# Stick-breaking log terms split into high and low fp32r parts, for single-pass products with constant matrices

## The edit

The masked `sp_l` of a pair is rounded to fp32r by ScalarE (`l_high`), and VectorE computes the rest (`l_low`). GpSimd makes fp32r copies of the two constant matrices once. In `sb_after` each fp32 product becomes two fp32r products, one for each part. In each iteration ScalarE's rounding stands behind the first two weight quarters of the next unit, VectorE's subtraction behind the first three. VectorE no longer waits for the previous pair's sign products before it writes `sp_l`; ScalarE waits for them before it writes `l_high`.

```diff
+        after_split = nc.alloc_sbuf_tensor_at("after_split", [P, 2, P], F32R, offset=kTm_at).ap()
+        l_high, l_low = (nc.alloc_sbuf_tensor_at(f"l_split{i}", [P, 2, 384], F32R,
+                                                 offset=after_at + 4 * 768 * i).ap() for i in range(2))
...
@@ TensorE, sb_after(p), for each head hh of the pair
-                    pe.wait_ge(l_masked, h + 1)
-                    ntri, nones = cst[:, C_NTRI:C_NTRI + P], cst[:, C_NONE:C_NONE + P]
-                    pe.matmul(zb[:, 0:T], ntri, sp_l[:, hh, 0:T], start=False, stop=False,
-                              skip_group_check=True)
-                    pe.matmul(zb[:, P:T], nones, sp_l[:, hh, T:T + P], start=False, stop=False,
-                              skip_group_check=True)
-                    pe.matmul(zb[:, T:T + P], ntri, sp_l[:, hh, T:T + P], start=False, stop=True,
-                              skip_group_check=True).then_inc(after_full, 1)
+                    if h == 0:
+                        pe.wait_ge(signs_ready, 1)
+                    pe.wait_ge(l_split, p + 1)
+                    for part in (l_high, l_low):
+                        pe.matmul(zb[:, 0:T], after_split[:, 0, :], part[:, hh, 0:T], start=False,
+                                  stop=False, skip_group_check=True)
+                        pe.matmul(zb[:, T:T + P], after_split[:, 0, :], part[:, hh, T:T + P],
+                                  start=False, stop=False, skip_group_check=True)
+                    for part in (l_high, l_low):
+                        i = pe.matmul(zb[:, P:T], after_split[:, 1, :], part[:, hh, T:T + P],
+                                      start=False, stop=part is l_low, skip_group_check=True)
+                    i.then_inc(after_full, 1)
@@ ScalarE
             for n in range(U_UPS):
                 high_of_unit(n + 1, (0, 1))
+                if 3 <= n < 7:
+                    act_e.wait_ge(l_masked, 2 * (n - 2))
+                    if n > 3:
+                        act_e.wait_ge(after_full, 2 * (n - 3))
+                    act_e.activation(fold(l_high), fold(sp_l), ACT.Copy).then_inc(l_rounded, 1)
@@ GpSimd
+            pool.wait_ge(sq_ready, 2)
+            pool.tensor_copy(after_split[:, 0, :], cst[:, C_NTRI:C_NTRI + P])
+            pool.tensor_copy(after_split[:, 1, :], cst[:, C_NONE:C_NONE + P]).then_inc(signs_ready, 1)
@@ VectorE
             for n in range(U_UPS):
                 low_of_unit(n + 1, (0, 1, 2))
+                if 3 <= n < 7:
+                    dve.wait_ge(l_rounded, n - 2)
+                    dve.tensor_tensor(fold(l_low), fold(sp_l), f32(fold(l_high)),
+                                      ALU.subtract).then_inc(l_split, 1)
...
                         dve.wait_ge(soft_ready, h + 1)
-                        if n > 2:
-                            dve.wait_ge(after_full, h - 1)
                         dve.scalar_tensor_tensor(sp_l[:, hh, :], bank[2 + 2 * ((n - 2) % 2) + hh][:, 0:384],
                                                  0.0, sp_t[:, hh, :], ALU.max, ALU.add).then_inc(l_ready, 1)
```

More of the change, by code:

```diff
@@ L154, in layer @@
         esel = nc.alloc_sbuf_tensor_at("esel", [P, 4, P], F32R, offset=kTm_at + 4 * 3 * HALF).ap()
+        after_at = -(-nc.sbuf_base // 32) * 32 + 4 * 3840
         scr = sb("scr", [P, 5632])
+        after_split = nc.alloc_sbuf_tensor_at("after_split", [P, 2, P], F32R, offset=kTm_at).ap()
+        l_high, l_low = (nc.alloc_sbuf_tensor_at(f"l_split{i}", [P, 2, 384], F32R,
+                                                 offset=after_at + 4 * 768 * i).ap() for i in range(2))
         wr = sb("wr", [P, KC, E])
@@ L276, in layer @@
         dve_step, act_step, filler_ready = sem("dve_step"), sem("act_step"), sem("filler_ready")
-        mask_ready = sem("mask_ready")
+        mask_ready, signs_ready = sem("mask_ready"), sem("signs_ready")
+        l_rounded, l_split = sem("l_rounded"), sem("l_split")
         xn0_ready, ang_ready, rope_ready = sem("xn0_ready"), sem("ang_ready"), sem("rope_ready")
```

## What the kernel has to compute

```python
def stick_breaking_attention(q, k, v):
    """A[t,s] = sigmoid(z_ts) * prod_{s<j<t} (1 - sigmoid(z_tj)), s < t; o_t = sum_s A[t,s] v_s."""
    ...
        z = jnp.einsum('bhqd,bhkd->bhqk', qb, k, preferred_element_type=jnp.float32) * scale
        mask = key_pos[None, :] < q_pos[:, None]
        log_rem = jnp.where(mask, jax.nn.log_sigmoid(-z), 0.0)
        after = lax.cumsum(log_rem, axis=log_rem.ndim - 1, reverse=True) - log_rem
        w = jnp.where(mask, jnp.exp(jax.nn.log_sigmoid(z) + after), 0.0)
        return jnp.einsum('bhqk,bhkd->bhqd', w.astype(v.dtype), v)
```

## Baseline

| | before |
|---|---|
| time, median of 3 runs | 1260.36 us (1260.17 to 1260.52) |
| profiled execution: its own time | 1258.33 us |
| profiled execution: span | 1256.6 us |
| TensorE matmul busy | 1212.8 us (97%) |
| VectorE busy | 426.8 us (34%) |
| ScalarE busy | 290.7 us (23%) |
| chain that ended last | PE 68%, DMA 27%, DVE 2%, ACT 1% |
| stretch 64.5 to 111.5 us: PE, DVE, ACT busy | 47.0, 29.7, 41.5 us of 47.0 |
| granted TensorE clock there | 1.00 |

### Profiler output for the unedited kernel

The page is one execution under the profiler, slowest core; times in us unless marked ns, Lnnn a source line. Parts: engine busy times, 40 slices in busy tenths (PEclk is TensorE's granted clock), DMA queues, the critical chain, the costliest instruction groups (busy, mean ns, idle before and its releaser), DMA issues.

```text
span 1256.6 us, 15217 instructions
## 1 busy us (share of the span) xinstructions
PE 1212.8 (97%) x6150; PEld 592.0 (47%) x6150; DVE 426.8 (34%) x777; ACT 290.7 (23%) x475; POOL 19.9 (2%) x27
## 2 busy tenths in 40 slices
PE   8999999999999999999999999999999999999996
PEld 8989998988533333333333333333333333332332
DVE  6656557655322222222222222222222222222223
ACT  6796464554310000100100001100010000000002
POOL 0011002000000000000000000000000000000000
PEclk9999999999999999999999999999999999999999
DMA  9553443865799999999999999999999999999994
GB/s 332 172 182 127 150 181 134 296 265 202 294 430 408 428 428 428 426 428 429 428 428 429 428 430 428 429 429 427 428 430 427 429 430 427 429 430 426 428 428 209
DMA packets 56313, 455.98 MB, mean 363 GB/s; under 512 B 5073, under 2 KB 9553, under 8 KB 31697
## 3 DMA queue, kind: packets, MB, share of 16 engines
q1 hardware_dynamic: 56272, 455.41, 88.0%
HBM read 453.30 MB, written 1.05 MB: 362 GB/s over the span
## 4 chain that ended last, share of the span: by engine, by line
PE 68%; DMA 27%; DVE 2%; SPq 1%; ACT 1%; issue 0%; DVEq 0%
DMA ring<-in_w_gate_up 25%; PE bank L898 23%; PE bank L924 12%; PE bank L494 6%; PE bank L496 6%; PE bank L495 6%; PE bank L842 3%; PE bank L859 3%; PE bank L852 1%; DMA ring<-in_w_down 1%; PE bank L871 1%; PE bank L888 1%; DMA ring<-in_w_in 1%; PE bank L914 1%; DVE ring_split L1306 1%; SPq L353 0%
## 5 line engine op out<-in xcount | busy, mean ns | idle before, releaser
L898 PE MATMUL bank<-ring,scr 128*64 128x512 f32 x2048 | 457.1, 596 | 23.3 <-DMA ring<-in_w_gate_up 21.4
L898 PEld LDWEIGHTS bank<-ring,scr 128*64 128x64 f32 x2048 | 139.8, 137 | 321.6 <-issue 259.3
L924 PE MATMUL bank<-ring,scr 128*64 128x512 f32 x1008 | 230.2, 598 | 2.2 <-DMA ring<-in_w_down 2.0
L1677 DVE TENSOR_TENSOR xs<-bank,xs 128x512 f32<-128x512 f32 x128 | 82.4, 686 | 357.3 <-PE bank L859 357.3
L1209 ACT ACTIVATE scr<-scr 128x512 f32<-128x512 f32 x32 | 20.2, 632 | 562.8 <-DVE scr L1700 562.8
L924 PEld LDWEIGHTS bank<-ring,scr 128*64 128x64 f32 x1008 | 67.0, 136 | 123.0 <-issue 116.3
L1306 DVE TENSOR_TENSOR ring_split<-ring,ring_split 128x1024 fp32r<-128x1024 f32 x88 | 106.4, 1222 | 48.0 <-ACT ring_split L978 47.2
L978 ACT ACTIVATE ring_split<-ring 128x1024 fp32r<-128x1024 f32 x88 | 92.3, 1060 | 68.8 <-PE bank L496 61.4
L1700 DVE TENSOR_SCALAR scr<-bank 128x512 f32<-128x512 f32 x32 | 22.1, 692 | 225.0 <-PE bank L898 225.0
L494 PE MATMUL bank<-hT_split,ring_split 128*128 128x256 f32 x320 | 91.2, 285 | 0.6 <-ACT ring L992 0.3
L495 PE MATMUL bank<-xn_split,ring_split 128*128 128x256 f32 x320 | 90.2, 282 | 0.0
(11 more groups left out here) (242 smaller groups left out, 1009.9 us busy)
## 6 DMA issues: line engine op xcount, KB each, us to landing
ring<-in_w_gate_up SPq DMA_DIRECT2D x128, 2048.0 KB, 32.6
ring<-in_w_down SPq DMA_DIRECT2D x63, 2048.0 KB, 34.4
ring<-in_w_in SPq DMA_DIRECT2D x9, 2048.0 KB, 9.1
ring<-in_w_mem_kv SPq DMA_DIRECT2D x4, 2048.0 KB, 8.2
ring<-in_w_out SPq DMA_DIRECT2D x2, 2048.0 KB, 7.7
ring<-in_w_mem_q SPq DMA_DIRECT2D x2, 2048.0 KB, 8.1
ring<-in_w_mem_o SPq DMA_DIRECT2D x2, 2048.0 KB, 8.5
ring<-in_w_in SPq DMA_DIRECT2D x4, 512.0 KB, 7.8
```

Source lines behind the costliest of these rows:

```text
L898: ins = pe.matmul(bank[k // 2][SLOTS * (k % 2):SLOTS * (k % 2) + SLOTS, :], xe[:, (j + 1) % 2, 2 * (q % 2) + r, q // 2, :], w[:, r, HALF * ...
L924: ins = pe.matmul(bank[2][SLOTS * h:SLOTS * h + SLOTS, :], actT[:, P * r + SLOTS * q:P * r + SLOTS * q + SLOTS], w[:, r, HALF * h:HALF * h ...
L1677: ins = dve.tensor_tensor(part, bank[b + h][:, :], part, ALU.add)
```

## Timing with the edit

The kernel now needs 0.59% more time.

The changed kernel took 1266.06 us (median of 5 runs, 1264.81 to 1270.12), the kernel before 1260.17 us (median of 5, 1258.51 to 1260.52). The ratio is 1.0059, with a 95% interval of 1.0049 to 1.0070: slower.

A forecast was written before the change was run, and what follows sets the result against it. TensorE was taken to bound the stage, without a gap in its dense units. Stalls of 6.0 us less 1.7 us saved in products made 4.3 us more: 1264.6 us, range 1261.6 to 1267.0.

The forecast's parts named there:

- The size of the loss: Whole kernel: 6.0 us of stalls less 1.7 us saved in the sign products, 4.3 us more.
- The waits of pairs 0, 2 and 3: TensorE at the sign products stalls for VectorE's low part: 2.1 us, 2.1 us and 1.75 us.
- The wait of pair 1: TensorE at pair 1's sign products: ScalarE's chain hardly moves with the first stall, so 0.1 us of waiting is left.
- The products: Sign products on TensorE: cheaper 256-column products save 0.2 us for each head, 1.7 us for eight.
- the 128-column part: Sign products over 128 columns: nothing won, one fp32r pass lasting 274 ns, each of two fp32 instructions 275 ns.
- The shift passes to the end: After the stage: following units are TensorE-bound, expert weights load as slots are released, so the 4.3 us reaches the end.

## Afterwards

### Why the prediction had the waits right and the loss too small

The forecast was 1264.6 us, 4.3 us slower: 6.0 us of waits for the low part, less 1.7 us for cheaper products. Measured were 1266.06 us, which is 5.9 us slower by the medians and 7.4 us by the ratio of 1.0059 (1.0049 to 1.0070).

**The main cause of the slowdown** is that TensorE waits for the low part of the log terms, which VectorE computes behind three weight parts. Two pairs of kernels show it. With the subtraction behind one weight part instead of three, and nothing else different, the changed kernel took 1257.77 us instead of 1266.06. With the old fp32 products and all the added work, it took 1267.45 us when TensorE waited for the subtraction, and 1258.75 us when it didn't (there VectorE alone waited for it, as its own earlier work, which cost nothing).

**The size of the loss: the term that failed is one that the sum did not have.** The forecast priced a wait at its length and put nothing for the clock behind it. After two of the three waits, TensorE ran at 1.2 GHz for a while (granted clock 0.50 from 64 to 68 us and from 116 to 124 us). From pair 0's first sign product to pair 1's, the profiled execution took 17.9 us, the kernel with the earlier subtraction 14.8 us: 3.1 us. From pair 3's first sign product to the end of the stage it took 84.9 us against 80.3 us: 4.6 us. Together that is 7.7 us, more than the waits themselves (5.7 us). The two add up to the stage (from the last dense product before the first sign products to the first transpose of the differential branch's output): 124.8 us with the earlier subtraction, 138.2 us in the profiled execution, 13.4 us more. The kernel before took 126.35 us there.

With unread products in the gaps, so that the clock held at 1.00, the stage took 131.4 us, 6.8 us less than in the profiled execution of the change. This is the clock's net price there; it is smaller than 7.7 us because TensorE, once slow, no longer had to wait for pair 1.

That execution took 1270.12 us, and the other four lost less. How much the clock cost in the median is known only roughly. With the unread products the kernel took 1263.88 us, against 1266.06 us for the change. Each against its own runs of the kernel before, the difference is 1.4 us by the medians and 2.9 us by the ratios, 1.0036 (1.0024 to 1.0048) and 1.0059 (1.0049 to 1.0070), whose intervals only just do not overlap. How this divides between the pairs, and whether it all arises in this stage, is open, since only one execution of the change was profiled.

The Trainium skill, TensorE: Matmul & The Clock Gate, section "Part 1: The HAM clock gate", says that the array runs at one of two rates, 1.2 or 2.4 GHz, by how busy it has been. The trace agrees: the granted clock behind two of the three waits is 0.50, and in every stretch of this stage with the gaps filled or gone it is 1.00.

**The waits of pairs 0, 2 and 3: right.** Forecast were 2.1, 2.1 and 1.75 us. The profile of the change has 1.87, 1.95 and 1.69 us of idle time, 5.5 us; with the start-up of the first product behind each wait, by the starts of the instructions, 2.0, 2.0 and 1.75 us. The reading that gave them was to follow VectorE's queue: it had finished the three weight parts only as TensorE came to the sign products or later, so whatever stands behind them is late.

**The wait of pair 1: a second step that failed, hidden by the first.** The forecast was 0.1 us, because ScalarE's chain of exponentials hardly moves with the first wait. The profiled execution shows no wait, but only because TensorE was late itself, at the lower clock. Where the clock stayed at 1.00, in the kernel with filling products, pair 1 did wait, 0.88 us, and 0.89 us with the old products. The chain does move. These are ScalarE's first functions of the next pair, before, in the change and with the filling products:

```profile
65.09 0.50 ACT L1075 ACTIVATE scr<-bank 128x384 f32<-128x384 f32 x1
...
67.57 0.49 ACT L1089 ACTIVATE scr<-bank 128x384 f32<-128x384 f32 x1 [1.09 <-PE bank L580]
...
65.49 0.49 ACT L1091 ACTIVATE scr<-bank 128x384 f32<-128x384 f32 x1 [0.36 <-PE bank L580]
```

Counted from the last dense product before pair 0's signs (61.65, 61.18 and 60.97 us) they start 3.4, 6.4 and 4.5 us later, and in the last two ScalarE waited for TensorE's scores (L580), which move with the wait. At a clock of 1.00 the stage therefore lost 5.1 us and not 4.3 us. That pair 1 cost nothing in the profiled execution was luck for the forecast.

**The products: right in size.** Forecast 1.7 us, measured 0.45 us for a pair, 1.8 us for four, at a clock of 1.00. The reading behind the 128-column part was weak: it compared how long single instructions last (274 and 275 ns), and they start every 0.11 us or less, so the duration does not show the pace.

**The shift passes to the end: right.** That stage was 11.9 us longer in the profiled execution and the span 11.8 us. The first load of expert weights, into a slot that the dense units free, was issued at 243.4 us instead of 232.1 us, and the first expert product started at 345.8 us instead of 333.3 us.

### What to carry to other kernels

A small instruction that is added to a helper engine should be placed by that engine's own queue at the moment its result is wanted: count what stands ahead of it and when that ends, not how busy the engine is on average (VectorE was 34% busy here, and its new result still came 1.7 to 2.0 us late). Follow the chain behind the first wait too: what feeds the next pair can move with it, as ScalarE's functions did here. Where the chief engine has no gaps, price a new wait at its length and ask whether the clock holds afterwards; behind three waits of 1.7 to 2.0 us it cost another 6.8 us in one execution and some 1.4 to 2.9 us in the median. When a profile shows the same instructions with longer durations after a wait, look at the granted clock before looking for contention.

### What the hardware showed that was not expected

Waits of 1.87 and 1.69 us were followed by the lower clock, and one of 1.95 us in the same execution was not. The length alone does not decide it. Where the dense products end and the experts begin, the granted clock also dips in some of the profiled executions and not in others: to 0.78 in the kernel before (320 to 325 us), to 0.50 with the filling products (335 to 340 us), and not at all with the earlier subtraction.

An fp32r pass over 128 columns needs no more than 0.06 us from start to start (76.86 to 76.92 us with the earlier subtraction), but the pass over 256 columns that follows it then takes 0.17 us (76.92 to 77.09), and two passes over 128 take 0.22 us (77.16 to 77.38). The weight loads of these passes start every 0.11 to 0.12 us, here on the weight-load timeline of the same kernel:

```profile
77.32 0.19 PEld L592 LDWEIGHTS bank<-l_split,after_split 128*128 128x128 f32 x1
77.43 0.19 PEld L594 LDWEIGHTS bank<-l_split,after_split 128*128 128x128 f32 x1
77.55 0.19 PEld L592 LDWEIGHTS bank<-l_split,after_split 128*128 128x128 f32 x1
77.66 0.19 PEld L594 LDWEIGHTS bank<-l_split,after_split 128*128 128x128 f32 x1
```

Six passes of a head therefore take 0.69 us, the six instructions of before 0.88 us (without the change-over to the products beside them), though each product over 256 columns fell from 0.44 us to two passes that would take 0.11 us each at the pace of the dense ones, and the short passes could go at 0.06 us. The Trainium skill, TensorE: Matmul & The Clock Gate, section "LDWEIGHTS (loading the stationary operand)", prices a load by its columns, as P / 1.2 ns, an estimate of 107 ns for 128 columns by that page. The trace agrees, with 0.11 to 0.12 us between loads. That the loads set the pace of the passes is argued from these lines, and no run here varied it.
